# Order of the loads at the begin, a modulation part moved, and heads taken in pairs in three attentions, in a two-block transformer kernel

### What is the reference?

```python
hn = rms_norm(x, norm_gains[i, 0])
m = stick_breaking_attention(hn, sb_w_qkv[j], sb_w_o[j])       # i == 0
m = dilated_attention(hn, dil_w_qkv[j], dil_w_o[j], rel_bias)  # i == 1
x = x + rms_norm(m, norm_gains[i, 1])
x = x + rms_norm(conv_ffn(rms_norm(x, norm_gains[i, 2]), ...), norm_gains[i, 3])
...
mod = jax.nn.silu(c) @ w_ada[i] + b_ada[i]                     # also with c_ctx for the context
h = modulate(rmsnorm(x, g_norm1[i]), sh1, sc1)                 # also hc of the context
ya = neighbourhood_attn(...); yb = diff_attn_blocks(...); yc = gmlp_gate(...)
x = x + gt1 * branch_merge(ya, yb, yc, gates, w_branch[i], w_out[i])
x = x + gt2 * ec_moe(modulate(rmsnorm(x, g_norm2[i]), sh2, sc2), w_router[i], w_e1[i], w_e3[i], w_e2[i])
...
# in each softmax attention, per head:
s = jnp.einsum('bqhd,bkhd->bhqk', q, k) * (dh ** -0.5)
p = jax.nn.softmax(s.astype(jnp.float32), axis=-1).astype(v.dtype)
jnp.einsum('bhqk,bkhd->bqhd', p, v)
```

### What was edited?

On SyncE's queue only the identity and mean matrices and x stand ahead of the ring. The rows with the gains go on ScalarE's queue; the other rows, the context, the bias tables and the rest of the constants go on GpSimd's, behind x. TensorE turns only x and the gain rows ahead of the first QKV products; the rest (`second_part`) stands between the first two panels of QKV and the next two. The first modulation part of three panels moves in the ring from the front to behind the QKV panels, and in the program into the steps of the stick-breaking attention that follow its fill work (`late`). The stick-breaking attention already took two heads per item; their products now alternate between the heads. In the dilated and the neighbourhood attention an item is now a pair of heads at one query tile: scores of the two heads are issued one after the other on different rows of the array, outputs on different columns, and maximum, reciprocal and output copy are one instruction for both. In the dilated attention two or three groups share a bank. The `late` argument, the second halves of the helpers on VectorE and ScalarE, and the moved buffers are cut here.

```diff
-    ada_gap(1)
     for i in range(2):
         w = a["sb_w_qkv"][0] if i == 0 else a["dil_w_qkv"][0]
 
         for c in (0, 2, 4, 5, 1, 3) if i == 0 else range(w.shape[1] // BRANCH):
             panel(w, c * BRANCH)
+        if i == 0:
+            ada_gap(1)
...
+        def param_rows():
+
+            taken = {}
+            for name, r, b, r0 in ROWS:
+                src = a[name]
+                dims = " ".join("abcd"[:len(src.shape)])
+                src = src.rearrange(f"{dims} -> ({dims})").rearrange("(r n) -> r n", n=P)
+                s0 = taken.get(name, 0)
+                taken[name] = s0 + r
+                yield name, src[s0:s0 + r, :], r, b, r0
...
-            pe.wait_ge(loads["consts"], 16)
-            pe.wait_ge(loads["rows"], 16 * len(ROWS))
-            for b, r in enumerate(ROW_BLOCKS):
+            def turn_rows(b):
+
+                r = ROW_BLOCKS[b]
                 o = banks.open("v")
                 if banks.due:
                     pe.wait_ge(*banks.due)
                 nc.tensor.transpose(o[:, 0:r], view(ROW_STAGE, 5, P)[0:r, b, :], ident[0:r, 0:r]).then_inc(banks.filled, 1)
+
+            def turn_tokens(stage):
+
+                for k in range(KT):
+                    o = banks.open("v")
+                    if banks.due:
+                        pe.wait_ge(*banks.due)
+                    src = view(stage, ST, D)
+                    for t in range(ST):
+                        ins = nc.tensor.transpose(o[:, t * P:(t + 1) * P], src[:, t, k * P:(k + 1) * P], ident)
+                    ins.then_inc(banks.filled, 1)
+
+            def second_part():
+
+                pe.wait_ge(loads["rows"], 16 * sum(b > 0 for _, _, b, _ in ROWS))
+                for b in range(1, 5):
+                    turn_rows(b)
+                pe.wait_ge(loads["ctx"], 16)
+                turn_tokens(C_STAGE)
+                pe.wait_ge(loads["relb"], 16)
+                pe.wait_ge(loads["bucket"], 16)
+                pe.wait_ge(zero_ready.sem, zero_ready.nth("pe"))
+                for g in range(3):
+                    o = banks.open("v")
+                    pe.wait_ge(*banks.due)
+                    mm(o[0:DIL_HEADS, 0:384], arena[0:33, RELB + g * DIL_HEADS:RELB + (g + 1) * DIL_HEADS],
+                       arena[0:33, BUCKET + g * 384:BUCKET + (g + 1) * 384], start=True, stop=True).then_inc(banks.filled, 1)
+
+            pe.wait_ge(loads["ident"], 16)
             pe.wait_ge(loads["x"], 16)
-            pe.wait_ge(loads["ctx"], 16)
-            for k in range(KT):
-                o = banks.open("v")
-                if banks.due:
-                    pe.wait_ge(*banks.due)
-                for t in range(4):
-                    src = view((X_STAGE, C_STAGE)[t // 2], ST, D)
-                    ins = nc.tensor.transpose(o[:, t * P:(t + 1) * P], src[:, t % 2, k * P:(k + 1) * P], ident)
-                ins.then_inc(banks.filled, 1)
-
-            pe.wait_ge(loads["relb"], 16)
-            pe.wait_ge(loads["bucket"], 16)
-            pe.wait_ge(zero_ready.sem, zero_ready.nth("pe"))
-            for g in range(3):
-                o = banks.open("v")
-                if banks.due:
-                    pe.wait_ge(*banks.due)
-                mm(o[0:DIL_HEADS, 0:384], arena[0:33, RELB + g * DIL_HEADS:RELB + (g + 1) * DIL_HEADS],
-                               arena[0:33, BUCKET + g * 384:BUCKET + (g + 1) * 384], start=True, stop=True).then_inc(banks.filled, 1)
+            turn_tokens(X_STAGE)
+            pe.wait_ge(loads["gain_rows"], 16 * sum(b == 0 for _, _, b, _ in ROWS))
+            turn_rows(0)
...
+            mean_square(H, S, KT, mean)
+            gemm_T(2, H, S, fresh=True)
+            second_part()
+            gemm_N(2, H, ST)
+            pe.wait_ge(loads["consts"], 16)
             pe.wait_ge(sc_ready.sem, sc_ready.nth("pe"))
-
-            mean_square(H, S, KT, mean)
-            ada_gap()
-            gemm_T(2, H, S, fresh=True)
-            gemm_N(2, H, ST)
             pe.wait_ge(qkv_ready.sem, qkv_ready.nth("pe"))
...
-                for h in (2 * b, 2 * b + 1):
-                    r, t = DH * (h % 2), h // 2
+                heads = []
+                for r in (0, DH):
                     o = banks.open("a")
                     if banks.due:
                         pe.wait_ge(*banks.due)
-                    mm(o[:, 0:S], SKT[r:r + DH, t, 0:P], SQT[r:r + DH, t, :], start=True, stop=True)
-                    mm(o[:, S:384], SKT[r:r + DH, t, P:S], SQT[r:r + DH, t, P:S], start=True, stop=True).then_inc(banks.filled, 1)
+                    heads.append((o, SKT[r:r + DH, b, :], SQT[r:r + DH, b, :]))
+                for o, kt, qt in heads:
+                    mm(o[:, 0:S], kt[:, 0:P], qt, start=True, stop=True)
+                for o, kt, qt in heads:
+                    mm(o[:, S:384], kt[:, P:S], qt[:, P:S], start=True, stop=True).then_inc(banks.filled, 1)
...
+                for k, (k0, k1, p0) in enumerate(((0, S, 0), (P, S, S))):
+                    for i in range(2):
+                        h = 2 * b + i
+                        ins = mm(o[DH * i:DH * (i + 1), k0:k1], SV[:, k, h * DH:(h + 1) * DH], Pr[:, i, p0:p0 + k1 - k0],
+                                 start=k == 0, stop=k == 1)
                 ins.then_inc(banks.filled, 1)
 
-            staged(2 * SB_HALF, (0, sb_scores), (2, sb_sums), (3, sb_out), fill=tiles_T(H, S) + tiles_T(H, S), over=SB_HALF)
+            def ada_next():
+                ada_part()
+                ada_fold()
+
+            staged(2 * SB_HALF, (0, sb_scores), (2, sb_sums), (3, sb_out), fill=tiles_T(H, S) + tiles_T(H, S), over=SB_HALF,
+                   late=[ada_part] + [ada_next] * (ADA_GAP - 1) + [ada_fold])
...
             def dil_scores(i):
-                h, t = items[i]
-                r = DH * (h % 2)
-                for g in range(3):
-                    o = banks.open("v")
-                    if banks.due:
-                        pe.wait_ge(*banks.due)
-                    c = g * 4 + h // 2
-                    mm(o[:, 0:(t + 1) * P], DQT[r:r + DH, c, t * P:(t + 1) * P],
-                                   DKT[r:r + DH, c, 0:(t + 1) * P], start=True, stop=True).then_inc(banks.filled, 1)
+                hp, t = items[i]
+                k = (t + 1) * P
+
+                for gs in ((0, 1), (2,)) if t else ((0, 1, 2),):
+                    heads = []
+                    for r in (0, DH):
+                        o = banks.open("v")
+                        if banks.due:
+                            pe.wait_ge(*banks.due)
+                        heads.append((o, r))
+                    for n, g in enumerate(gs):
+                        c = g * 4 + hp
+                        for o, r in heads:
+                            ins = mm(o[:, n * k:(n + 1) * k], DQT[r:r + DH, c, t * P:(t + 1) * P], DKT[r:r + DH, c, 0:k],
+                                     start=True, stop=True)
+                            if n == len(gs) - 1:
+                                ins.then_inc(banks.filled, 1)
...
+                    for j in range(2):
+                        h = 2 * hp + j
+                        ins = mm(o[DH * j:DH * (j + 1), 0:P], DV[:, k, g * BRANCH + h * DH:g * BRANCH + (h + 1) * DH],
+                                 DPT[i % 2][:, j * len(tiles) + n, :], start=n == 0, stop=n == len(tiles) - 1)
...
-                    h, t = items[n]
-                    r, (k0, k1) = DH * (h % 2), keys(t)
-                    o = banks.open("v")
-                    if banks.due:
-                        pe.wait_ge(*banks.due)
-                    mm(o[:, k0 * P:k1 * P], QT2[r:r + DH, h // 2, t * P:(t + 1) * P],
-                                   KT2[r:r + DH, h // 2, k0 * P:k1 * P], start=True, stop=True).then_inc(banks.filled, 1)
+                    hp, t = items[n]
+                    k0, k1 = keys(t)
+                    for r in (0, DH):
+                        o = banks.open("v")
+                        if banks.due:
+                            pe.wait_ge(*banks.due)
+                        mm(o[:, k0 * P:k1 * P], QT2[r:r + DH, hp, t * P:(t + 1) * P],
+                           KT2[r:r + DH, hp, k0 * P:k1 * P], start=True, stop=True).then_inc(banks.filled, 1)
...
                 def na_pv(n):
-                    h, t = items[n]
-                    r, (k0, k1) = DH * (h % 2), keys(t)
+                    hp, t = items[n]
+                    k0, k1 = keys(t)
                     pe.wait_ge(pt_ready.sem, pt_ready.nth("pe"))
                     o = banks.open("v")
                     if banks.due:
                         pe.wait_ge(*banks.due)
                     for k in range(k0, k1):
-                        ins = mm(o[r:r + DH, 0:P], V2[:, k, h * DH:(h + 1) * DH], PT2[n % 2][:, k, :],
-                                 start=k == k0, stop=k == k1 - 1)
+                        for j in range(2):
+                            h = 2 * hp + j
```

(138 more changed lines are left out.)

138 lines of the change are left out of this document (59 added, 79 removed).

### What does the profiler show before the change?

One profiled execution on the slowest core, in us unless ns is written; L12 is line 12 of the kernel. 1 busy time (PEld: TensorE's weight loads), 2 busy tenths in 40 slices (PEclk: granted clock), 3 DMA queues, 4 the chain that ended last, 5 costly groups with the idle time before them and its releaser, 6 DMA issues.

```text
span 3121.5 us, 30855 instructions
## 1 busy us (share of the span) xinstructions
PE 2756.1 (88%) x13271; PEld 1632.0 (52%) x13271; DVE 811.8 (26%) x1735; ACT 506.5 (16%) x1045; POOL 50.5 (2%) x76
## 2 busy tenths in 40 slices
PE   6989999999999999999997888988999996666766
PEld 4658887677885444444443323323456884222322
DVE  2343402153522534332212010111334412000001
ACT  1340001031002012122202111011211321000001
POOL 0000000000001100000000000000200000000000
PEclk8999999989999999999998999999999998777776
DMA  9346446417447311121213999999521334999996
GB/s 311 135 173 197 157 148 245 159 50 247 151 146 188 101 54 43 40 80 45 76 67 121 421 421 421 418 422 392 135 72 64 122 121 199 420 421 421 421 421 256
DMA packets 201225, 663.80 MB, mean 213 GB/s; under 512 B 13384, under 2 KB 59054, under 8 KB 151811
## 3 DMA queue, kind: packets, MB, share of 16 engines
q1 hardware_dynamic: 193987, 644.50, 54.0%
q0 software_dynamic: 7104, 17.34, 2.6%
HBM read 660.67 MB, written 9.57 MB: 215 GB/s over the span
## 4 chain that ended last, share of the span: by engine, by line
PE 71%; DMA 22%; DVE 3%; ACT 2%; issue 1%; SPq 0%; DVEq 0%; ACTq 0%
PE ps L447 38%; DMA ring<-in_w_e 22%; PE ps L468 7%; PE ps L948 6%; PE ps L579 5%; PE ps L494 2%; PE ps L538 1%; PE ps L903 1%; PE ps L769 1%; PE ps L747 1%; PE ps L929 1%; PE ps L758 1%; PE ps L554 1%; PE ps L801 1%; PE ps L823 1%
## 5 line engine op out<-in xcount | busy, mean ns | idle before, releaser
L447 PE MATMUL ps<-normed,ring 128*128 128x256 f32 (+1 forms) x3456 | 944.5, 434 | 30.9 <-issue 18.4
L948 PE MATMUL ps<-ring,arena 128*32 128x256 f32 (+1 forms) x4608 | 642.4, 540 | 211.7 <-DMA ring<-in_w_e 206.2
L447 PEld LDWEIGHTS ps<-normed,ring 128*128 128x128 f32 x3456 | 659.0, 192 | 294.7 <-issue 224.6
L948 PEld LDWEIGHTS ps<-ring,arena 128*32 128x32 f32 (+1 forms) x4608 | 204.9, 135 | 629.9 <-DMA ring<-in_w_e 329.4
L447 PE MATMUL ps<-arena,ring 128*128 128x256 f32 (+1 forms) x832 | 257.9, 468 | 6.6 <-DVE small L1071 6.6
L1136 DVE COPY arena<-ps 128x256 f32<-128x256 f32 (+1 forms) x152 | 79.9, 529 | 647.9 <-PE ps L447 315.9
L468 PE MATMUL ps<-ring,normed 128*128 128x512 f32 x512 | 222.0, 592 | 0.0
L447 PEld LDWEIGHTS ps<-arena,ring 128*128 128x128 f32 x832 | 158.6, 193 | 97.0 <-issue 75.5
L579 PE MATMUL ps<-arena,ring 128*128 128x256 f32 x704 | 156.8, 387 | 8.7 <-DVE arena L1185 8.7
L468 PEld LDWEIGHTS ps<-ring,normed 128*128 128x128 f32 x512 | 96.7, 190 | 117.3 <-issue 117.2
L579 PEld LDWEIGHTS ps<-arena,ring 128*128 128x128 f32 x704 | 136.7, 195 | 28.7 <-DVE arena L1185 9.4
(11 more groups left out here) (215 smaller groups left out, 1943.4 us busy)
## 6 DMA issues: line engine op xcount, KB each, us to landing
ring<-in_w_e SPq DMA_DIRECT2D x384, 1024.0 KB, 15.4
ring<-in_w_in SPq DMA_DIRECT2D x56, 1024.0 KB, 6.8
ring<-in_w_ada SPq DMA_DIRECT2D x48, 1024.0 KB, 7.3
ring<-in_ffn_w_up SPq DMA_DIRECT2D x88, 512.0 KB, 6.6
ring<-in_ffn_w_down SPq DMA_DIRECT2D x22, 1024.0 KB, 5.0
ring<-in_dil_w_qkv SPq DMA_DIRECT2D x18, 1024.0 KB, 7.3
ring<-in_sb_w_qkv SPq DMA_DIRECT2D x12, 1024.0 KB, 16.3
ring<-in_w_branch SPq DMA_DIRECT2D x12, 1024.0 KB, 7.4
```

The costliest lines, as they stand in the source:

```text
L447: ins = mm(o[:, 0:n], slots[k // 4][:, k % 4, f * P:(f + 1) * P], src[:, k, 0:n], start=k == 0, stop=k == kts - 1)
L948: ins = mm(o[w * g:w * g + w, 0:cols], lhs(2 * c + j), slot[:, j, g * cols:(g + 1) * cols], start=c == 0 and j == 0, stop=c == KT // 2 - 1 ...
```

### How fast was the old version?

| | |
|---|---|
| time, median of 3 runs | 3118.34 us (3117.12 to 3120.02) |
| profiled execution: its own time, its span | 3123.84 us, 3121.5 us |
| TensorE busy (share of the span) | 2756.1 us (88%) |
| VectorE, ScalarE, GpSimd busy | 811.8, 506.5, 50.5 us |
| mean granted TensorE clock | 0.937 |
| chain that ended last | TensorE 71%, transfers 22%, VectorE 3%, ScalarE 2% |
| moved from and to HBM | 663.80 MB, mean 213 GB/s |

### What happened to the run time?

Change in run time: -2.9%.

The changed kernel took 3030.72 us in the median (3029.25 to 3031.87, 4 runs), beside 3119.18 us for the kernel before on the same chip. The ratio is 0.971 (95% interval 0.9695 to 0.9724), about 88 us less. The span of the profiled execution fell from 3121.5 to 3027.5 us.

The account below looks back on a forecast made before the run. Bounds taken by stage: weight waits at the begin, TensorE itself in the neighbourhood attention, transfers in the expert stage. Terms -18 (begin), -20, -11 (neighbourhood) and -9 (dilated) sum to -58, giving 3060 us, range 3038 to 3084.

Parts of the forecast that it names:

- Three modulation panels stand in the ring ahead of the QKV panel: At the begin: TensorE, done with the modulation panels at 38.0 us, waits 12.7 us and begins QKV at 50.65 us.
- x lands near 8 us, QKV begins near 24 us: -26: At the begin: x and QKV panels first, some 15 us of transposes, squares and scaling after x; QKV earlier, -26 us.
- the moved work +6: Between two QKV panels: the context, row and bias work comes back there, +6 us.
- a lower clock +2: At the begin: the first QKV panel may run at a lower granted clock, +2 us.
- the modulation parts +2: In the stick-breaking attention's tail, where TensorE has idle time: each part takes under 4 us of it, +2 us.
- Matmuls on different column groups run together, and so will those on different row groups: On TensorE's array: the trace shows overlap for column groups (0.11 against 0.43 us a record); the same is taken for row groups.
- halving gives -27 at best: Neighbourhood attention, layer 0: halving outputs (27.8 us) and scores (15.7 + 10.4 us) saves at most 27 us.
- -20 in layer 0, -11 in layer 1: Neighbourhood attentions, bound by TensorE without waits: savings taken as 20 us, and 11 us in layer 1 with its smaller count.
- Dilated attention -9: Of 58 us, pairs halve outputs (21.1) and wider scores (15.1) and shorten VectorE's list; fill and drain lengthen: -9 us.
- The expert stage starts earlier by as much: Expert stage behind the attentions: bound by its own transfers, it starts earlier by the 58 us saved.
- Nothing for the rest: All other stretches, such as feed-forward parts and merges: the forecast put 0 us on them.
- The slower outcome, 3140 us: All attentions: row pairs don't overlap, TensorE waits at a lower clock; 25 us more per layer against 18; chance 0.03.

### Why the forecast had the cause and missed the size

The forecast was 3060 us, with a range of 3038 to 3084 us, from 58 us saved. Measured were 3030.7 us, 88 us saved (94 between the two traces): the direction held, the sum fell short and the time lies below the range. The main cause of the outcome is that in three attentions TensorE, whose work filled nearly the whole stretch, now runs the products of two heads at the same time on the two halves of its array, and changes half as often from one kind of product to the next: the three stretches are 32.7, 17.9 and 16.0 us shorter. The second cause is that the first QKV product begins at 17.84 instead of 50.65 us. When TensorE's order alone was changed so that the heads' products were no longer neighbours in most steps, 38.3 of these 66.6 us came back, and the kernel took 36.5 us more; by an estimate for one step of layer 0, 1.72 of 2.07 us were products that no longer ran at once, the rest the changes. When the begin and the place of the modulation part were undone, the kernel took 3062.96 us, and the three attentions kept their new times to 0.03 us.

Of the 36 us by which the traces' 94 us pass the forecast's 58, 26.6 lie in the three attentions (66.6 us against 40) and 9.2 at the begin and in the work moved behind it (27.2 against 18).

- **Three modulation panels stand in the ring ahead of the QKV panel, and TensorE waits 12.7 us for it.** Right. With the old begin and the new attentions a wait of 15.1 us ended in QKV at 54.74 us. The ring has seven slots of one chunk, and three modulation panels take six of them; the second chunk of the first QKV panel must wait until a modulation part has been read, and SyncE's queue waited up to 9.6 us at a time for that. With the changed ring but the old order of loads, QKV began at 22.14 us: 4.3 of the 32.8 us belong to x going first, the other 28.5 to the ring's order together with the context, row and bias work that was put behind the first QKV panels. By an estimate from the rows some 18 are the panels' and 11 that work's; no run parts them.
- **x lands near 8 us, QKV begins near 24 us: -26; the moved work +6, a lower clock +2, the modulation parts +2.** The terms were mis-sized, and they add to -16 where the sum took -18. x landed at 6.3 us, and from there transposes, squares, mean, root and scaling took 11.5 us, not 15; before, the stretch from the first transpose to the first modulation product (13.95 to 29.49 us) was 15.5 us long, but it also held the turning of the context. QKV began 32.8 us earlier. The work put between the QKV panels took 4.2 us. The lower clock cost nothing against before: the first QKV products took 29.55 us at a mean granted clock of 0.94, and 29.98 us at 0.93 before. The modulation part in the tail of the stick-breaking attention cost little: that attention took 75.1 us from its first step (108.1 to 183.2 us) before and 76.7 us after.
- **Matmuls on different column groups run together, and so will those on different row groups.** Right, and in full. In layer 0 the outputs' covered time went from 27.8 to 14.0 us (columns) and the scores' from 17.2 + 11.0 to 8.2 + 5.6 us (rows), with records of the same mean length to 5 ns. The Trainium skill, "TensorEngine Tiling (Array Packing)", sections Theoretical Speedup and Key Properties, gives up to 2x for a dimension of at most 64 and tiles that run in parallel. The trace agrees, with 1.13 us for four score records beside 1.12 us for two.
- **In the neighbourhood attentions halving gives -27 at best; -20 in layer 0, -11 in layer 1.** This is the step that failed. No row stood behind the discount from 27 to 20: but for 6.7 us at the start of the one in layer 0, TensorE had no waits there, so nothing could give the gain back. And -27 was not the most. Measured were -32.7 and -17.9 us. In layer 0 TensorE's covered time fell by 30.2 us (155.19 to 125.00) and its gaps by 2.5 us. A pair of heads shares more than the halved products: the transposes of a pair follow each other (covered time 18.0 to 14.0 us), and there are half as many changes from one kind of product to the next, on which the forecast put nothing. For two key tiles, one head took 0.62 us of scores, 0.58 of outputs and 0.59 of transposes, 3.58 us for two; a pair takes 0.63, 0.59 and 1.02 us, 2.24.

  An estimate of the shares in layer 0, from the same rows: scores and outputs stream as many columns as 96 records of 512, 41.3 us at the 0.43 us that such a record takes, so running two at once is worth 20.6 us; the forecast's 27 was half of a covered time that also held part of the changes. The changes cost 0.52 us for an item (from scores to outputs 0.20, to transposes 0.16, and back to scores 0.16), and 16 items fewer save some 8 us. The GEMM tiles between went from 58.4 to 56.6 us, as the mean granted clock of the stretch rose from 0.97 to 1.00. In layer 1 the same working gives 13.8 and 4.2 us, 18.0 of the measured 17.9. So the -20 came near what running at once alone gives, but by chance: its reason was a discount that the rows don't show.
- **Dilated attention -9: pairs halve the products, but fill and drain lengthen.** The mechanism was right and the size off. TensorE's work covered 54.07 us of a stretch of 58.07: it was the limit there too. It now covers 29.89 us, 24.2 less, and its idle time rose from 4.0 to 12.1 us and gave back 8.1, not the larger part. The longest wait, ahead of the first transposes, grew from 2.27 to 4.83 us, and one of 1.81 us now stands near the end, so the longer fill and drain are there. The forecast left out the narrow scores and the transposes, whose covered time fell from 8.5 to 3.7 and from 13.4 to 10.4 us. Part of the 16.0 us is the clock: the mean granted clock of the stretch was 0.85 before and 0.92 after. The same code at 0.85, in the run with the loads back on one queue, took 44.64 us, 13.4 less than before. VectorE's shorter list is worth some 2 us here (46.80 us with its instructions split by head, against these 44.64, at the same granted clock of 0.85) and next to nothing in the neighbourhood attentions (+0.5 and 0.0 us with it undone).
- **The expert stage starts earlier by as much.** Right: bound by transfers before and after, the stretches that hold it changed by 2.0 and 1.5 us.
- **Nothing for the rest.** The first feed-forward part took 3.1 us more. Its up products took 152.20 us before (granted clock 1.00) and 153.89 after (0.99), its down products 77.78 and 79.07 us (0.98 and 0.96). In the three runs that share the changed code there the up products took 152.20 us at 1.00, and in the run with the old begin and the old code there 153.84 at 0.99: the time goes with the granted clock and not with the change. Why the clock differed stays open.
- **The slower outcome, 3140 us.** It didn't come, and it doesn't add up from its own figures: 25 us more in each of two layers, against 18 at the begin, give 3150 us.

### What carries over to other kernels?

Where an engine's covered time fills the whole stretch, its waits are near zero and no other engine is near its own limit, a cut in that engine's work comes back whole, as in the two neighbourhood attentions (VectorE busy 75.9 of 163 us in layer 0); a discount needs a wait in the rows. Where the others are closer, as in the dilated attention (VectorE 42.9 of 58.1 us), part of it comes back as waits (24.2 us cut, 8.1 given back). Products of heads with 64 rows or 64 columns should be neighbours in TensorE's queue, so that two use the array at once; here the outputs of one head, put between the scores of two, undid it. In a ring of weights, what stands first is what the first long stage waits for, so that side panels go where TensorE idles.

### What did the runs show that had not been expected?

A change between products on half of the array and products of another kind costs TensorE time by itself. 16 records of 512 columns last 6.87 us, 0.43 each, so two heads' scores of 512 columns side by side are 0.86 us of streaming, and from their start to that of the outputs 1.06 us pass; the sixteen output records stream for as long, and 1.02 us pass to the transposes. That is 0.20 and 0.16 us for each change, and pairs make half as many. Where the kind changes but both use the full array it costs less: from four transposes, 0.43 us of columns, to a GEMM tile 0.50 us pass (1152.06 to 1152.56), 0.07 more. The Trainium skill, "TensorEngine Tiling (Array Packing)", section Key Properties, says that a change of the tiling mode drains TensorE. The trace agrees, with these 0.16 to 0.20 us beside 0.07.

In the stick-breaking attention, whose items were pairs already, the alternating order brought nothing to the scores: the four products of two heads in one step, head by head (start us, us; before)

```profile
134.70 0.71 PE L620 MATMUL ps<-arena 64*128 64x256 f32 x4
135.23 0.39 PE L621 MATMUL ps<-arena 64*128 64x128 f32 x4
135.56 0.91 PE L630 MATMUL ps<-arena,constants 128*128 128x384 f32 x2
```

and alternating (after)

```profile
106.12 0.70 PE L651 MATMUL ps<-arena 64*128 64x256 f32 x4
106.65 0.39 PE L653 MATMUL ps<-arena 64*128 64x128 f32 x4
106.97 0.91 PE L662 MATMUL ps<-arena,constants 128*128 128x384 f32 x2
```

take 0.86 and 0.85 us until the next kind of product starts. Standing next to each other was enough for the scores; strict alternation was not needed.
